# The modulation phase of an encoder trunk, dissolved into the input projection

**Profiler page.** How to read it: one execution, slowest core, us unless ns; L and a number is a source line. 1 busy time by engine, 2 the same in 40 slices (tenths; PEclk the granted TensorE clock), 3 DMA queues, 4 the chain that set the end, 5 groups by cost and what they waited for, 6 DMA issues and landing times. The chain is left out here.

```text
span 3940.1 us, 44905 instructions
## 1 busy us (share of the span) xinstructions
PE 3361.8 (85%) x15476; PEld 2131.8 (54%) x15476; DVE 1916.9 (49%) x4130; ACT 1228.4 (31%) x2933; POOL 312.4 (8%) x393
## 2 busy tenths in 40 slices
PE   8799999968999997898695999869788879589980
PEld 1245555537788887798353444434466645344440
DVE  5522364039999992787575000055355533501008
ACT  0011222224444442564561222122244423212212
POOL 0000011010001001121000011010000000011001
PEclk9899999968999996999796999989899989799995
DMA  9612222251111101231631999863222143199986
GB/s 360 208 52 60 60 60 72 69 180 32 35 35 35 35 28 60 67 112 60 228 140 69 330 358 368 293 224 118 87 75 67 59 142 111 47 341 364 363 296 224
DMA packets 377619, 583.61 MB, mean 148 GB/s; under 512 B 57054, under 2 KB 262366, under 8 KB 377202
## 3 DMA queue, kind: packets, MB, share of 16 engines
q1 hardware_dynamic: 309912, 356.12, 27.8%
q0 software_dynamic: 31312, 110.26, 7.9%
q10 hardware_dynamic: 36244, 115.29, 7.6%
HBM read 456.90 MB, written 124.70 MB: 148 GB/s over the span
## 5 line engine op out<-in xcount | busy, mean ns | idle before, releaser
L425 PE MATMUL inp__bank<-inp__hT,inp__w 128*128 128x512 f32 (+1 forms) x1536 | 559.4, 524 | 10.0 <-DMA inp__w<-in_ab_w_in_dram 8.0
L2572 PE MATMUL moe__bank<-moe__wgu,moe__xT 128*128 128x512 f32 x1024 | 455.9, 598 | 15.3 <-DMA moe__wgu<-in_moe_w_up_dram 13.7
L425 PEld LDWEIGHTS inp__bank<-inp__hT,inp__w 128*128 128x128 f32 x1536 | 290.3, 191 | 271.7 <-issue 251.6
L2572 PEld LDWEIGHTS moe__bank<-moe__wgu,moe__xT 128*128 128x128 f32 x1024 | 191.2, 192 | 235.9 <-issue 223.5
L2082 PE MATMUL close__bank<-close__w_out,close__catT 128*128 128x512 f32 x640 | 285.2, 600 | 21.6 <-DMA close__w_out<-in_at_w_out_dram 10.9
L2690 DVE TENSOR_TENSOR moe__hid<-moe__sg,moe__bank 128x256 f32<-128x256 f32 x64 | 27.0, 421 | 487.4 <-ACT moe__sg L2633 487.4
L462 ACT ACTIVATE inp__z<-inp__bank 128x512 f32<-128x512 f32 (+1 forms) x96 | 50.4, 525 | 608.6 <-PE inp__bank L425 608.6
L2589 PE MATMUL moe__bank<-moe__wdn,moe__hidT 128*128 128x512 f32 x512 | 230.5, 593 | 2.9 <-ACT moe__hidT L2637 2.9
L2972 PE MATMUL cq__bank<-cq__w,cq__hT 128*128 128x512 f32 x480 | 210.7, 596 | 12.6 <-DMA cq__w<-in_at_w_in_dram 12.6
L2082 PEld LDWEIGHTS close__bank<-close__w_out,close__catT 128*128 128x128 f32 x640 | 120.6, 192 | 167.5 <-issue 140.6
L544 DVE TENSOR_TENSOR inp__acc<-inp__z 128x1284 f32<-128x1284 f32 x15 | 22.5, 1498 | 302.2 <-PE inp__bank L437 262.0
(11 more groups left out here) (459 smaller groups left out, 5973.1 us busy)
## 6 DMA issues: line engine op xcount, KB each, us to landing
moe__wdn<-in_moe_w_down_dram ACTq DMA_DIRECT2D x64, 1024.0 KB, 8.5
moe__wgu<-in_moe_w_gate_dram SPq DMA_DIRECT2D x64, 1024.0 KB
moe__wgu<-in_moe_w_up_dram SPq DMA_DIRECT2D x64, 1024.0 KB
ada__w<-in_ada_w_dram SPq DMA_DIRECT2D x18, 2048.0 KB, 11.3
scratch_y_rows<-moe__y ACTq DMA_DIRECT2D x64, 512.0 KB, 8.9
scratch_zt<-inp__tb SPq DMA_DIRECT2D x32, 640.0 KB, 4.8
inp__w<-in_ab_w_in_dram POOLq DMA_DIRECT2D x31, 512.0 KB, 4.6
ada__wv<-in_ada_w_dram SPq DMA_DIRECT2D x6, 2048.0 KB, 15.0
```

The lines of the kernel that those rows point to most:

```text
L425: mm = nc.tensor.matmul(zbank[j][g][:, 0:n], w[:, j, k, :], hT[:, k, t0:t0 + n], start=k == 0, stop=k == KC - 1)
L2572: mm = pe.matmul(bank[2 + j][:], xT[:, j, k, :], wgu[:, j, k].rearrange("p a n -> p (a n)"), start=k == 0, stop=k == KC - 1)
```

**Starting point.**

- time, median of 3 runs: 3938.22 us (3929.48 to 3940.34)
- span of the profiled execution: 3940.1 us
- PE busy over the span: 3361.8 us (85%)
- DVE busy over the span: 1916.9 us (49%)
- ACT busy over the span: 1228.4 us (31%)
- mean granted PE clock, 156 to 206 us (rows loaded and turned): 0.57
- mean granted PE clock, 206 to 244 us (first two chunks): 0.94
- mean granted PE clock, 244 to 436 us (ten chunks): 1.00

**Task.**

```python
def ada_modulation(c, w, b):                      # w: (1024, 3072) for each of 4 sub-layers
    mod = (jax.nn.silu(c) @ w + b)[:, None, :]
    return jnp.split(mod, 3, axis=-1)             # shift, scale, gate
...
h = x * (1 + scale) + shift
z = h @ ab_w_in                                   # the input projection of the first mixer
```

**Modification.**

`ada_modulation` is gone. In `input_projection` the rows load through six buffers and are turned four tiles at a time; ScalarE copies them to `hT` unscaled. Meanwhile the 8 MB of weights for the first shift and scale arrive in four pieces, and TensorE makes shift and scale as columns from them: blocks of 128x128 weights, with two columns of conditioning moving. VectorE then scales `hT` in place. The remaining ten parts ("units", 4 MB each) are loaded between the chunks' stores and summed on VectorE: eight row blocks times the conditioning in two halves, then a 32x32 transpose and a reduction, and TensorE folds the four groups of partitions with one small product into a PSUM bank that the turned chunks also use. Six units lie in the first 12 chunks, four in chunks 21 to 31. The loops over chunks are unrolled.

```diff
-def ada_modulation(nc, a):
...
+    UNITS = [(0, 2)] + [(m, part) for m in range(1, 2 * DEPTH) for part in range(3)]
...
+        FOLD_IN = {2 * u + 3: u for u in range(6)} | {25: 6, 27: 7, 29: 8, 31: 9}
+        ROW_STORE = {2 * u + 2: u for u in range(6)} | {24: 6, 26: 7, 28: 8, 30: 9}
+        UNIT_LOAD = {2 * u - 3: u for u in range(2, 8)} | {23: 8, 25: 9}
...
+                def load_unit(u):
+                    m, part = UNITS[u]
+                    if u < 2:
+                        sp.wait_ge(col_mm, 2 * u + 2)
+                    else:
+                        sp.wait_ge(half_done, 2 * (u - 2) + 2)
+                    sp.dma_start(wv[:, u % 2], ada_dram[m, :, :, part * D:(part + 1) * D]).then_inc(wv_l[u % 2], 16)
...
+                for t in range(4):
+                    load_x(t)
+                load_piece(0)
+                load_piece(1)
+                load_x(4)
+                load_x(5)
+                sp.wait_ge(xt, KC)
+                load_x(6)
+                load_x(7)
+                load_piece(2)
+                load_piece(3)
+                load_x(8)
+                load_x(9)
+                load_unit(0)
+                load_unit(1)
...
+                def columns(n):
+
+                    pe.wait_ge(piece_l[n], 16)
+                    for b in range(4 * n, 4 * n + 4):
                         for k in range(KC):
...
+                            mm = pe.matmul(bank[7][:, 2 * b:2 * b + 2], wv[:, n // 2, k, (b % 8) * P:(b % 8 + 1) * P], c_silu[:, k, :],
+                                           start=k == 0, stop=k == KC - 1)
+                    mm.then_inc(col_mm, 1)
...
+                        if g == 0 and c in FOLD_IN:
+                            fold_unit(c, FOLD_IN[c])
...
+                turn_rows(0)
+                pe.wait_ge(silu_done, 1)
+                columns(0)
+                columns(1)
+                turn_rows(1)
+                columns(2)
+                columns(3)
+                turn_rows(2)
+                pe.wait_ge(fold_l, 16)
+                pe.wait_ge(raw, 3 * KC)
+                project(0)
+                for c in range(1, CHUNKS):
+                    project(c)
+                    turn(c - 1)
+                turn(CHUNKS - 1)
...
+                        dve.tensor_scalar(hT[:, k, t0:t0 + n], hT[:, k, t0:t0 + n], scol[:, KC + k, q:q + 1], scol[:, k, q:q + 1],
+                                          ALU.mult, ALU.add).then_inc(ht, 1)
...
+                for c in range(RWC):
+                    shift(c, c, cb_ready, cb_ready, c)
+                    unit_half(c // 2, c % 2, c // 2 - 1 if c > 1 and c % 2 == 0 else None)
+                    if c % 2:
+                        unit_sums(c // 2)
...
+                    if c >= GATE0 - 3:
+                        if c < GATE0 - 1:
+                            unit_half(6, c - GATE0 + 3)
+                        else:
+                            unit_sums(6)
+                for u in (7, 8):
+                    unit_half(u, 0)
+                    unit_half(u, 1, u - 1)
+                    unit_sums(u)
...
     scratch("at_o", (T, D))
-    ada_modulation(nc, a)
     input_projection(nc, a)
```

More of the change, by code:

```diff
@@ L307, in input_projection @@
     w_dram = a["ab_w_in"][0].rearrange("(k p) n -> p k n", p=P)
+    ada_dram = a["ada_w"].rearrange("l s (k p) n -> (l s) p k n", p=P)
     GR = ((0, 512), (512, 512), (1024, 256))
+    UNITS = [(0, 2)] + [(m, part) for m in range(1, 2 * DEPTH) for part in range(3)]
+    NU = len(UNITS)
+    XR, XB = 6, 6
     with Phase(nc, "inp") as ph:
         ident = ph.sb("ident", [P, P])
+        fold = ph.sb("fold", [P, 32])
+        c_col = ph.sb("c_col", [P, KC, 2])
+        c_exp = ph.sb("c_exp", [P, KC, 2])
+        c_silu = ph.sb("c_silu", [P, KC, 2])
         hT = ph.sb("hT", [P, KC, T])
-        x = ph.sb("x", [P, 2, D])
-        scol = ph.sb("scol", [P, 2, 2, KC])
+        x = ph.sb("x", [P, XR, D])
+        bcol = ph.sb("bcol", [P, 2 * KC])
+        scol = ph.sb("scol", [P, 2 * KC, 2])
+        wv = ph.sb("wv", [P, 2, KC, D])
+        acc_m = ph.sb("acc_m", [P, 2, D])
+        work = ph.sb("work", [P, 2 * D])
+        part_sum = ph.sb("part_sum", [P, 2, 64])
+        bias = ph.sb("bias", [64, 4 * DEPTH + 4, 32])
+        row = ph.sb("row", [64, 2, 32])
         w = ph.sb("w", [P, 2, KC, P])
@@ L358, in _, with load_x, load_piece @@
-                with sp.Fori(1, 2) as p:
-                    for j in range(2):
-                        at = sp.snap(2 * p + (j + 1))
-                        row = sp.snap((2 * p + j) * P)
-                        sp.wait_ge(xt, at)
-                        sp.dma_start(x[:, j], x_dram[ds(row, P), :]).then_inc(x_loaded[j], 16)
+                def load_x(t):
+                    sp.dma_start(x[:, t % XR], x_dram[rows_of(t), :]).then_inc(x_l[t // 4], 16)
+                def load_piece(n):
+                    sp.dma_start(wv[:, n // 2, :, (n % 2) * 512:(n % 2 + 1) * 512],
+                                 ada_dram[0, :, :, n * 512:(n + 1) * 512]).then_inc(piece_l[n], 16)
@@ new lines, in load_unit, with store_row @@
+                def load_unit(u):
[5 more added lines that the diff above has]
+                    sp.dma_start(wv[:, u % 2], ada_dram[m, :, :, part * D:(part + 1) * D]).then_inc(wv_l[u % 2], 16)
+                def store_row(u):
+                    m, part = UNITS[u]
+                    sp.wait_ge(row_r, u + 1)
+                    for q in range(2):
+                        sp.dma_start(mod[m, q, part * D:(part + 1) * D].rearrange("(c i) -> c i", i=32),
+                                     row[32 * q:32 * q + 32, u % 2]).then_inc(row_st[u % 2], 16)
@@ new lines, in _ @@
+                for q, src in enumerate((a["c_prompt"], a["c_sample"])):
+                    sp.dma_start(c_col[:, :, q], src.rearrange("a (k p) -> p (a k)", p=P),
+                                 allow_slow_non_contiguous=True).then_inc(c_l, 16)
+                sp.dma_start(ident[:], a["const_f"][:, CONST["ident"]]).then_inc(ident_l, 16)
+                for t in range(4):
[3 more added lines that the diff above has]
+                load_x(4)
@@ L368, in _ @@
                                  allow_slow_non_contiguous=True).then_inc(taps_l, 16)
-                with sp.Fori(2, TILES // 2) as p:
-                    for j in range(2):
-                        at = sp.snap(2 * p + (j + 1))
-                        row = sp.snap((2 * p + j) * P)
-                        sp.wait_ge(xt, at)
-                        sp.dma_start(x[:, j], x_dram[ds(row, P), :]).then_inc(x_loaded[j], 16)
-                sp.sem_inc(stored[0], 16)
-                sp.sem_inc(stored[1], 16)
@@ L378, in store @@
-                def store(c, j):
-                    at, col = (3 * c + 6, c * P) if isinstance(c, int) else (sp.snap(3 * c + 6), sp.snap(c * P))
-                    sp.wait_ge(t_ev, at)
-                    sp.dma_start(zt[:, ds(col, P)].rearrange("(t p) f -> p t f", p=P), tb[:, j]).then_inc(stored[j], 16)
-                with sp.Fori(0, CONV0 // 2) as p:
-                    for j in range(2):
-                        store(2 * p + j, j)
-                for c in range(CONV0, CONV0 + 8):
-                    sp.wait_ge(normed_r, c - CONV0 + 1)
-                    store(c, c % 2)
@@ L389, in _, with store @@
-                with sp.Fori(CONV0 // 2 + 4, LOW0 // 2) as p:
-                    for j in range(2):
-                        store(2 * p + j, j)
-                for c in range(LOW0, CHUNKS):
-                    if c < AB0:
-                        sp.wait_ge(cb_ready, c + 3)
-                        sp.dma_start(zf[(c - LOW0) * P:(c - LOW0 + 1) * P, :], cb[:, c % 2]).then_inc(zf_stored[c - LOW0], 16)
-                    store(c, c % 2)
+                def store(c):
+                    if CONV0 <= c < CONV0 + 8:
+                        sp.wait_ge(normed_r, c - CONV0 + 1)
+                    sp.wait_ge(t_ev, 3 * c + 3)
+                    sp.dma_start(zt[:, c * P:(c + 1) * P].rearrange("(t p) f -> p t f", p=P), tb[:, c % 2]).then_inc(stored[c % 2], 16)
@@ L397, in _ @@
+                for c in range(CHUNKS):
+                    if LOW0 <= c < AB0:
+                        sp.wait_ge(cb_ready, c + 1)
+                        sp.dma_start(zf[(c - LOW0) * P:(c - LOW0 + 1) * P, :], cb[:, c % 2]).then_inc(zf_stored[c - LOW0], 16)
+                    store(c)
+                    if c in UNIT_LOAD:
+                        load_unit(UNIT_LOAD[c])
+                    if c in ROW_STORE:
+                        store_row(ROW_STORE[c])
                 for j in range(2):
-                    sp.wait_ge(stored[j], 16 * (CHUNKS // 2 + 1))
+                    sp.wait_ge(stored[j], 16 * (CHUNKS // 2))
+                    sp.wait_ge(row_st[j], 32 * (NU // 2))
@@ L404, in _ @@
                 pe.wait_ge(ident_l, 16)
-                pe.sem_inc(xt, 2)
-                with pe.Fori(0, TILES // 2) as p:
-                    for j in range(2):
```

(276 more changed lines are left out.)

112 lines of the change are left out of this document (43 added, 69 removed).

**Estimate beforehand.** Modulation was taken as bound by transfers, the projection by TensorE; a first product near 85 us instead of 205.9 us saves 121 us, less 3 us for hiccups and folds, 118 us: 3820 us, range 3798 to 3858 us.

**After the run.** Faster: a run takes 3.2% less time than it did.

The changed kernel takes 3813.53 us (median of 4 runs, 3809.77 to 3816.92) against 3938.62 us for the kernel before on the same chip: a ratio of 0.9681, with a 95% interval of 0.9664 to 0.9699. The forecast was 3820 us.

What follows compares the result with a forecast made beforehand.

Steps and rivals of the forecast that it cites:

- the hiding is nearly free: Input projection: ten later parts on VectorE fit behind TensorE, 34 us of 38 us in a pair of chunks.
- 3 us for the folds: Input projection: allowance of 3 us for hiccups and the folds, leaving 118 us saved of 121 us.
- The reduction: In each unit on VectorE: estimated at 2.4 us, within the 25.5 us a unit adds.
- The start: Ahead of the first projection product: first product near 85 us instead of 205.9 us, so 121 us saved.
- The term for the column products: In the start: 128 column products show as 256 weight loads of 0.20 us, 52 us, starting near 20 us.
- the 10 us for 48 transposes: In the start: 48 row transposes behind and between the column products add about 10 us.
- the bad case: In the start: at half the clock the 256 loads cost 104 us, and 70 us are saved.
- the last transfer: In the start: remaining transfers take 43 us at 338 GB/s; with some 7 us of start-up, last piece near 50 us.
- The slow way out: Loads at half clock, sums twice their time: a pair needs 54 us, six lose 96 us, kernel near 3964 us; slower 0.03.

**Why the prediction was right.**

**The main cause.** The change is worth 125 us because 42 MB of modulation weights that later phases need, ten parts of twelve, no longer stand ahead of the input projection; they stream and are summed behind it, where VectorE and the transfers were mostly idle (42.6 of 192 us busy, and 63 GB/s, in ten chunks before). With these parts put back ahead, in a phase of their own, and all the rest of the change kept, the kernel took 3944.9 us, a ratio of 1.0006 to the kernel before (0.9990 to 1.0023): nothing was left of the gain. The first product then started at 213.4 us, against 77.9 us with the change and 205.9 us before.

**That the hiding is nearly free.** This step was right. The forecast put 34 us of VectorE work against 38 us of TensorE in two chunks, and allowed 3 us for the folds. VectorE was busy for 32.6 of 38.0 us, and two chunks kept their 38.0 us. With the parts back in a phase ahead, the stretch from the first product to the last turned chunk is 4.7 us shorter (606.8 against 611.5 us), about ten folds of 0.49 us. The stretch as a whole still equals the 612.0 us of before, since a pair of chunks without folds now takes 37.6 us where it took 38.0 us; the chunks' loops were unrolled in the same change, and whether that is the reason was not tried. The reduction, put at 2.4 us, took 2.29 us. The Trainium skill (VectorE: DVE Perf Modes, section The TRN2 errata) gives a float32 tensor_tensor of N elements (N + 151) / 0.96 ns, for 2,048 an estimate of 2.29 us. The reduction over 2,048 elements agrees with it here.

**The start: a right sum from two wrong steps, which is luck.** The forecast put the first product "near 85 us", and it came at 77.9 us. The term for the column products, 256 weight loads at 0.20 us, 52 us, measured 49.5 us, and the 10 us for 48 transposes measured 10.1 us. But the step behind the first term failed. It took the duration of a record (0.20 us, from a stretch granted 0.94 of the full clock) for the distance between records, and supposed that the clock would be up. The granted clock was 0.56 in the mean. Where it was 1.00, such products were 0.116 us apart (32 in 3.71 us, with half of them left out) or 0.113 us (with 128 columns moving instead of two); where it was 0.50, they were 0.21 us apart (62 in 13.0 us). So one error nearly doubled the price and the other nearly halved it. The transposes had the same luck: the 48 took 5.6 us at a granted clock of 1.00. With that step fell the price of the bad case: "at half the clock the 256 loads cost 104 us" was double counted, since most of the loads ran at half clock already, and all 256 at 0.21 us would be about 54 us. The Trainium skill (Perfetto Trace Analysis, section on the Tensor Engine instruction) says that the end of a TensorE record is estimated by the profiler and not observed. The 256 records of 304 ns inside 49.5 us agree with that, though loads that overlap would look the same; either way such work is priced by its starts.

**What set the start.** That TensorE and not the transfers would end the start was right. With half of the column products left out, the first product came 25.0 us earlier, at 52.9 us. The forecast had the last transfer in near 50 us, with a start-up of some 7 us that no row was given for; in that run the last weights for shift and scale had landed at 42.0 us, and the last rows by 48.9 us. The start came 7 us early because each piece of the sum was a little smaller: the products began at 18.3 us and not near 20, took 49.5 us and not 52, and the first product followed the last transpose after half a microsecond and not 2, since VectorE had begun to scale while the last tiles were turned.

**The slow way out.** The forecast's way to a slower kernel needed weight loads at half the clock and VectorE sums of twice their time. Half the clock came for most of the column products, but at 0.21 us a load and not 0.41. The sums took 1.284 us against the 1.285 us of a like instruction before.

**What to carry to other kernels.**

Ask of each piece of a first phase who reads it first: what only later phases need can leave the front, and it is worth its whole length there if another engine has idle time behind a bound one, here 135 us for 5 us of folds. The rest of the new start was worth nothing by itself: with the ten parts back ahead, the first product came 7.5 us later than before the change. Its column products ran at a granted clock of 0.56 then; with 128 columns moving the start was 24.4 us shorter, so an estimate from these two numbers is that the rest would gain some 17 us with the clock up. That was not run, and what each part of the start is worth alone was not tried.

Price a stream of small TensorE products by the distance of their starts, and look at the granted clock in that stretch; a busy share of 100% does not say that the clock is up.

**What the runs showed of the hardware that was not expected.**

TensorE's clock was at its lower level for most of 49 us of column products that followed each other without a gap in the records (granted 0.56 in the mean of both halves, 0.50 in the last 13 us of each). Moving 126 more columns of zeros through the same weights brought it to 1.00 and made the kernel 27.2 us faster, though it is more work. The Trainium skill (TensorE: Matmul & The Clock Gate, section Part 1: The HAM clock gate) names the two levels of 1.2 and 2.4 GHz; the granted 0.50 and 1.00 here agree with that.

The Trainium skill (TensorE: Matmul & The Clock Gate, section LDWEIGHTS (loading the stationary operand)) gives a load of P columns P / 1.2 ns, for 128 columns an estimate of 107 ns. The 0.113 to 0.116 us between records at a granted clock of 1.00 are near that. The 0.21 us at 0.50 are not, and the measurement decides: the loads went with the granted clock here.
